# Final RMS norm of a two-block fp32 network: the output's transposes moved among the last products, the norm's factor applied in the copies out

## What was changed

The gain is put on the eight tiles before the norm's factor is known: in the loop of the last updates, VectorE forms YF = X * gain after each pair. `down` calls the new `turned_out` where it called `norm_sums` for the final norm: per tile, two matmuls sum the squares with the squares as the stationary operand, so that the sum of a token lands on the token's partition, and two transposes turn YF into banks 4, 7, 5 and 0. The spread over all partitions is gone. Root and reciprocal work on 128x2, and four copies out of PSUM, two on VectorE and two on ScalarE, multiply by the factor of the partition. The store is four DMAs of 256 KB.

```diff
@@ -158,7 +158,8 @@
 CHUNKS = dict(STAGES)
 
 STAT_BANK = [6, 4, 0, 0, 6, 4, 3, 3, 6, 6, 0, 6, 6]
-ROW_BANK = {1: 4, 3: 0, 5: 4, 7: 3, 8: 6, 9: 6, 10: 6, 11: 6, 12: 6}
+ROW_BANK = {1: 4, 3: 0, 5: 4, 7: 3, 8: 6, 9: 6, 10: 6, 11: 6}
+OUT_BANK = ((4, 7), (5, 0))
 CTX_BANK = {8: 5, 9: 7, 10: 7}
 CTX_DONE = {8: 1, 9: 2, 10: 3}
 ROWS_DONE = {n: i + 1 for i, n in enumerate(ROW_BANK)}
@@ -601,11 +602,12 @@
                 plain(f"out{layer}", d["w_out_2"][layer])
                 gate_up(f"gu{layer}", d["w_gate_up_2"][layer])
                 down(f"dn{layer}", d["w_down_2"][layer])
-            for t in range(2):
-                sp.wait_ge(S("out_ev0"), t + 1)
-                sp.wait_ge(S("out_ev1"), t + 1)
-                sp.dma_start(d["out"][0, P * t:P * t + P, :], OUTS[:, t, :]).then_inc(S("out_dma"), 16)
-            sp.wait_ge(S("out_dma"), 32)
+            for a in range(2):
+                for t in range(2):
+                    sp.wait_ge(S(f"out_ev{t}"), a + 1)
+                    sp.dma_start(d["out"][0, P * t:P * t + P, 512 * a:512 * a + 512], OUTS[:, t, 512 * a:512 * a + 512])\
+                      .then_inc(S("out_dma"), 16)
+            sp.wait_ge(S("out_dma"), 64)
 
 
         @block.gpsimd
@@ -1113,10 +1115,13 @@
 
             root_table()
             squares(lambda k: X[:, k, 0:TX], lambda k: SQ1[:, k, :], lambda k: act.wait_ge(S("xd"), 2 * KT + k + 1))
-            norm_std(12, 2)
-            for t in range(2):
-                act.wait_ge(S("out_tr"), 2 * t + 2)
-                act.activation(OUTS[:, t, 512:], PS[:, 2 * t + 1, :], ACT.Copy).then_inc(S("out_ev1"), 1)
+            act.wait_ge(S("n_ss"), 13)
+            act.activation(STD[:, 0:2], PS[:, 6, 0:2], ACT.Sqrt, scale=1.0 / D, bias=EPSC[:, 0:1]).then_inc(S("n_std"), 1)
+            act.wait_ge(S("n_rt"), 13)
+            act.wait_ge(S("out_tr"), 2)
+            for a in range(2):
+                act.activation(OUTS[:, 1, 512 * a:512 * a + 512], PS[:, OUT_BANK[1][a], :], ACT.Identity, scale=STD[:, 3:4])\
+                   .then_inc(S("out_ev1"), 1)
 
 
         @block.vector
@@ -1732,17 +1737,20 @@
                 for m in range(KT):
                     acc_ready(dve, f"dn{layer}", inst, m, nt)
                     gated_update(acc(m, nt), m, 40, "xd")
+                    if layer == 1 and m % 2:
+                        for k in (m - 1, m):
+                            dve.wait_ge(S("xd"), 2 * KT + k + 1)
+                            dve.tensor_scalar(YF[:, k, :], X[:, k, 0:TX], par("norm_final_2", k), None, ALU.mult).then_inc(S("yf"), 1)
                     if layer == 0 and m == 1:
                         split_w(None, FIRST["qkv1"] + AHEAD - 1)
 
-            dve.wait_ge(S("xd"), 3 * KT)
-            norm_row(12, 2)
-            for k in range(KT):
-                dve.scalar_tensor_tensor(out=YF[:, k, :], in0=X[:, k, 0:TX], scalar=par("norm_final_2", k), in1=rms_row(12),
-                                         op0=ALU.mult, op1=ALU.mult).then_inc(S("yf"), 1)
-            for t in range(2):
-                dve.wait_ge(S("out_tr"), 2 * t + 1)
-                dve.tensor_copy(OUTS[:, t, 0:512], PS[:, 2 * t, :]).then_inc(S("out_ev0"), 1)
+            dve.wait_ge(S("n_std"), 13)
+            dve.reciprocal(STD[:, 2:4], STD[:, 0:2]).then_inc(S("n_rt"), 1)
+            dve.wait_ge(S("n_rt"), 13)
+            dve.wait_ge(S("out_tr"), 2)
+            for a in range(2):
+                dve.tensor_scalar(OUTS[:, 0, 512 * a:512 * a + 512], PS[:, OUT_BANK[0][a], :], STD[:, 2:3], None, ALU.mult)\
+                   .then_inc(S("out_ev0"), 1)
 
 
         @block.tensor
@@ -1854,7 +1862,9 @@
                         if end and (m + 1) % per_bank == 0:
                             b = m // per_bank
                             last.then_inc(S("acc" if m < KT - 1 else "pe_done"), 1)
-                            if b >= lag:
+                            if b >= lag and n_norm == 12:
+                                turned_out(range(per_bank * (b - lag), per_bank * (b - lag + 1)))
+                            elif b >= lag:
                                 norm_sums(n_norm, n_stat(n_norm), squared, range(per_bank * (b - lag), per_bank * (b - lag + 1)))
                     if not end:
                         last.then_inc(S("pe_done"), 1)
@@ -1865,6 +1875,23 @@
                     if inst == 1 and j in (8, 9):
                         taps(0, j - 8)
                 steps(pe, stage, body, tail=2)
+
+            def turned_out(ks):
+
+                for k in ks:
+                    pe.wait_ge(S("n_sq"), KT * 12 + k + 1)
+                    for t in range(2):
+                        last = pe.matmul(PS[:, 6, t:t + 1], SQ1[:, k, t * P:t * P + P], ONES[:, 0:1],
+                                         start=k == 0 and t == 0, stop=k == KT - 1, skip_group_check=True)
+                    if k == KT - 1:
+                        last.then_inc(S("n_ss"), 1)
+                    pe.wait_ge(S("yf"), k + 1)
+                    if k == 4:
+                        pe.wait_ge(S("xd"), 2 * KT + 2)
+                    for t in range(2):
+                        last = pe.transpose(PS[:, OUT_BANK[t][k // 4], k % 4 * P:k % 4 * P + P], YF[:, k, t * P:t * P + P], IDENT[:, :])
+                    if k % 4 == 3:
+                        last.then_inc(S("out_tr"), 1)
 
             def mod_turn(turn=1, bank=5, rows=MROW):
 
@@ -2474,15 +2501,7 @@
                 steps(pe, f"gu{layer}", gate_up2)
                 down(f"dn{layer}", inst, SHI2, SLO2, nt, 10 + 2 * layer, (SQ2, SQ1)[layer])
 
-            norm_sums(12, 2, SQ1, range(6, KT))
-            norm_rows(12)
-            pe.wait_ge(S("xd"), 3 * KT)
-            for t in range(2):
-                for a in range(2):
-                    for k in range(4 * a, 4 * a + 4):
-                        pe.wait_ge(S("yf"), k + 1)
-                        last = pe.transpose(PS[:, 2 * t + a, k % 4 * P:k % 4 * P + P], YF[:, k, t * P:t * P + P], IDENT[:, :])
-                    last.then_inc(S("out_tr"), 1)
+            turned_out(range(6, KT))
 
 
 # ---- launch: one core; inputs and outputs as the reference has them ----
```

## The program it belongs to

```python
x = x + gate2 * swiglu_2(modulate(rms_norm_2(x, norm_ffn), shift2, scale2), w_gate_up, w_down)   # layer 1
return rms_norm_2(x, norm_final)

def rms_norm_2(x, gain):
    y = x * lax.rsqrt(jnp.mean(x * x, axis=-1, keepdims=True) + EPS)
    return y * gain
```

## The kernel as it stood

| what | before |
|---|---|
| median of 3 runs | 1937.15 us (1934.96 to 1940.01) |
| the profiled execution | 1936.27 us, span 1934.5 us |
| busy share of the span | PE 97%, PE weight load 82%, VectorE 52%, ScalarE 41% |
| granted TensorE clock, 1895 to 1925.3 us / 1925.3 to 1931 us | 1.00 / 0.53 |
| PE busy, 1921.4 to 1925.3 us / 1925.3 to 1931 us | 2.03 of 3.90 us / 4.83 of 5.70 us |

### Its profile

How to read it: one execution, slowest core, us unless ns; L and a number is a source line. 1 busy time by engine, 2 the same in 40 slices (tenths; PEclk the granted TensorE clock), 3 DMA queues, 4 the chain that set the end, 5 groups by cost and what they waited for, 6 DMA issues and landing times.

```text
span 1934.5 us, 27669 instructions
## 1 busy us (share of the span) xinstructions
PE 1875.3 (97%) x11404; PEld 1582.2 (82%) x11404; DVE 1004.5 (52%) x1209; ACT 797.0 (41%) x1000; POOL 121.3 (6%) x116
## 2 busy tenths in 40 slices
PE   6999999999998999999999999999999989999998
PEld 5779895788996888767888778888887978988898
DVE  5656575577655436753334422223226585566664
ACT  5434435445445434254323422213225435445543
POOL 3000111300013101000000100000001010000000
PEclk8999999999998999999999999999999999999999
DMA  9996476767442422133224233332355312556651
GB/s 261 304 272 233 140 265 248 230 174 207 182 153 80 134 87 88 55 121 98 94 87 116 80 100 103 87 108 87 122 225 182 125 65 66 189 138 191 188 191 61
DMA packets 296588, 287.02 MB, mean 148 GB/s; under 512 B 8827, under 2 KB 273682, under 8 KB 291371
## 3 DMA queue, kind: packets, MB, share of 16 engines
q1 hardware_dynamic: 294152, 279.88, 45.4%
q0 software_dynamic: 2112, 5.68, 1.0%
q10 hardware_dynamic: 227, 0.06, 0.0%
HBM read 283.07 MB, written 2.38 MB: 148 GB/s over the span
## 4 chain that ended last, share of the span: by engine, by line
PE 88%; DVE 4%; POOL 2%; ACT 2%; issue 1%; DMA 1%; SPq 0%; ACTq 0%; POOLq 0%; DVEq 0%
PE PS L1753 20%; PE PS L1755 19%; PE PS L1754 19%; PE PS L1793 12%; PE PS L1794 6%; PE PS L2366 2%; PE PS L1905 1%; POOL X L648 1%; PE PS L2328 1%; PE PS L2354 1%; POOL SQ L632 1%; DVE WLO L1129 1%; PE PS L2392 1%; PE PS L1920 1%; PE PS L2180 1%
## 5 line engine op out<-in xcount | busy, mean ns | idle before, releaser
L1129 DVE TENSOR_TENSOR WLO<-RAW,WHI 128x2048 fp32r<-128x2048 f32 x210 | 485.3, 2312 | 379.7 <-ACT WHI L700 379.6
L700 ACT ACTIVATE WHI<-RAW 128x2048 fp32r<-128x2048 f32 x210 | 400.6, 1909 | 259.8 <-PE PS L1755 237.6
L1753 PE MATMUL PS<-AHL,WHI 128*128 128x512 f32 (+1 forms) x1424 | 487.7, 342 | 2.9 <-DVE AHL L1236 2.6
L1755 PE MATMUL PS<-AHL,WLO 128*128 128x512 f32 (+1 forms) x1424 | 481.7, 338 | 0.0
L1754 PE MATMUL PS<-AHL,WHI 128*128 128x512 f32 (+1 forms) x1424 | 481.7, 338 | 0.0
L1793 PE MATMUL PS<-AHL,WHI 128*128 128x512 f32 x1056 | 379.6, 404 | 6.0 <-DVE AHL L1236 4.2
L1753 PEld LDWEIGHTS PS<-AHL,WHI 128*128 128x128 f32 x1424 | 270.8, 190 | 37.7 <-issue 6.9
L1794 PE MATMUL PS<-AHL,WLO 128*128 128x256 f32 x1056 | 297.6, 282 | 0.0
L1754 PEld LDWEIGHTS PS<-AHL,WHI 128*128 128x128 f32 x1424 | 270.9, 190 | 29.8 <-issue 1.4
L1755 PEld LDWEIGHTS PS<-AHL,WLO 128*128 128x128 f32 x1424 | 270.7, 190 | 29.0
L1793 PEld LDWEIGHTS PS<-AHL,WHI 128*128 128x128 f32 x1056 | 201.9, 191 | 65.2 <-issue 16.3
(11 more groups left out here) (281 smaller groups left out, 1909.2 us busy)
## 6 DMA issues: line engine op xcount, KB each, us to landing
RAW<-in_w_in_dram SPq DMA_DIRECT2D x98, 512.0 KB, 4.5
RAW<-in_ffn_w_gu_dram SPq DMA_DIRECT2D x88, 512.0 KB, 5.5
RAW<-in_w_gate_up_dram SPq DMA_DIRECT2D x88, 512.0 KB, 4.9
MRAW<-in_w_mod_dram SPq DMA_DIRECT2D x32, 1024.0 KB, 7.1
RAW<-in_ffn_w_down_dram SPq DMA_DIRECT2D x44, 512.0 KB, 4.3
RAW<-in_w_down_dram SPq DMA_DIRECT2D x44, 512.0 KB, 3.9
RAW<-in_w_out_dram SPq DMA_DIRECT2D x24, 512.0 KB, 4.4
RAW<-in_w_o_attn_dram SPq DMA_DIRECT2D x16, 512.0 KB, 3.9
```

The source lines that it names most:

```text
L700: act.activation(WHI[:, c % RING, :], RAW[:, c % RING, :], ACT.Copy).then_inc(S("hi_done"), 1)
L1129: dve.tensor_tensor(WLO[:, c % RING, :], RAW[:, c % RING, :], WHI[:, c % RING, :].bitcast(F32), ALU.subtract)\
L1753: pe.matmul(out, whi, xhi, start=first, stop=False, skip_group_check=shared)
L1755: return pe.matmul(out, wlo, xhi, start=False, stop=last, skip_group_check=shared)
```

## Measured

About level: a run takes 0.2% less time than it did.

The changed kernel takes 1933.03 us (median of 20 runs, 1927.22 to 1937.46) against 1937.04 us (20 runs, 1932.72 to 1940.42): a ratio of 0.998 with a 95% interval of 0.9972 to 0.9987, so 2.5 to 5.4 us less. The forecast of 1933.7 us was 0.7 us off.

The account below looks back on a forecast made before the run. TensorE sets the pace up to the last product, then a serial tail. The last product ends about 2 us later, but the last copy 3.7 us earlier; store effects about cancel, so 3.5 us less: 1933.7 us, range 1930.4 to 1936.8.

Parts of the forecast that it names:

- the work moved ahead isn't free: Among the last products, where TensorE is full: each pair of tiles adds four one-column sums and four transposes, about 1.4 us.
- most transposes: In the serial tail after the last product: most of the sixteen transposes, 4.85 us before, leave it.
- the price of that work: TensorE among the products: about 1.4 us per pair of tiles, where the old sums took 0.36 us.
- a last product 2 us later: TensorE: two pairs of tiles between the products move the last product's end to near 1923.3 us.
- The old sums: TensorE among the products before the change: the sums that the new pair's work replaces, taken as 0.36 us.
- 3.7 us had been said: End of the tail: the last copy was to end near 1927.7 us, 3.7 us earlier than before.
- the third pair: Behind the last product: its sums and transposes run during VectorE's last updates and weightings, to about 1925.0 us.
- the handovers: Tail behind the fourth pair: root and reciprocal with their handovers between engines, 0.4 us.
- the copies: End of the tail: two scaled copies on each of two engines, 1.3 us.
- smaller pieces and more issues cancel out: Final store: four issues of 0.34 us instead of two, each landing some 2.6 us after issue, about no net effect.
- The other side: Sums and transposes cost twice as much between products: about 1940 us; slower by over 0.3% had chance 0.03.
- the clock: TensorE at half clock, as in the old transposes: one of three possible causes of doubled cost; new transposes priced at full clock.

## Looking back

### Why the prediction was right, and which terms were off

**The main cause.** The kernel became 4.0 us faster (1937.04 to 1933.03 us, ratio 0.998, interval 0.9972 to 0.9987) because weighting and turning the output no longer wait for the norm's factor. From the first update of X in the last chunk to the end, the kernel took 18.53 us before and 14.78 us after. The changed kernel with that wait alone put back took 17.96 us for this stretch and 1936.75 us as a whole, no different from before. So 3.14 of the 3.75 us hang on the wait (17.96 us against 14.82 us for the same kernel without it and with the transposes equally behind the products). The scatter between executions of one kernel, 8 to 11 us, is larger than these gains, so the parting rests on the stretch.

The saving, step by step, in us of this stretch:

| step | stretch | saved |
|---|---|---|
| kernel before | 18.53 | |
| sums on the token's partition, no spread, factor in the copies, four stores; turning still behind the factor | 17.96 | 0.57 |
| the same with TensorE kept busy in its waits, so that its clock stays at 1.00 (a single run) | 16.68 | 1.28 |
| turning no longer waits for the factor, transposes behind the last product | 14.82 | 1.86 |
| transposes among the products (the changed kernel) | 14.78 | 0.04, no difference |

The parts hold in this order. The copies can apply the factor only because it lies on the token's partition, so the cut wait was not run with the old norm chain, and what it would bring alone stays open.

**Right: the work moved ahead isn't free.** The prediction charged the sums and transposes among the products in full, because TensorE is full there. With all transposes taken out from among the products and put behind the last one, the kernel took 1932.99 us and the stretch 14.82 us: the place is worth nothing that can be read (0.04 us). What pays is that the transposes don't wait for the factor. The prediction saw that they waited for the whole norm, but it listed the spread, the reciprocal of 64 columns and the transposes as what leaves the tail and didn't say which of these pays. Of "most transposes" half left: eight of sixteen still stand behind the last product, as its own sum had it.

**Mis-sized: the price of that work.** It said about 1.4 us for a pair of tiles and a last product 2 us later. The trace shows 1.24 us: 0.68 us of sums and not 0.95, 0.56 us of transposes and not 0.44. The 0.95 us was the length of the eight records in the timeline, in which their start overlaps the product before them. In the kernel with all transposes behind the products such eight records show both lengths, 0.95 us in the timeline (the first eight) and 0.79 us in the chain of waits (the next eight; the first take as long there):

```profile
1918.82 0.95 PE L1884 MATMUL PS<-ONES,SQ 128*128 128x1 f32 x8
```

```profile
1921.31 0.79 PE PS L1884 x8
```

The old sums cost 0.56 us and not 0.36 us, since the chain has 0.32 us for the first product behind them and 0.12 us for the others:

```profile
1917.37 0.36 PE PS L1920 x16
1917.73 0.32 PE PS L1753
1918.05 0.12 PE PS L1754
```

Counted from the first update, the last product ends after 6.75 us with the change and after 5.37 us without it: 1.38 us later, not 2. The last copy ended 4.49 us earlier (10.94 against 15.43 us after the first update), where 3.7 us had been said. Of these 0.8 us, 0.6 us are the earlier last product. Behind it the third pair took 1.24 us and not 1.7, while the handovers (0.52 us, said 0.4) and the copies (1.41 us, said 1.3) took a little more.

**Mis-sized: the store.** The prediction let smaller pieces and more issues cancel out. In fact the end came 3.84 us after the last copy, against 3.10 us before: 0.74 us given back. It isn't the pieces, for with two stores of 512 KB the stretch was 15.28 us, half a microsecond longer. The copies now end so close together that 1.05 MB has to go out in one run, some 4.3 to 4.5 us from the first issue to the end, and the last copy no longer sets the end. The two errors, 0.8 us one way and 0.7 us the other (of which the forecast had left 0.2 us), nearly cancelled; 3.5 us was forecast, and 3.75 us measured in this stretch. That the forecast came out so close is luck in these two terms.

**The other side didn't come.** Slower would have needed sums and transposes at twice their price, by weight loads, waits or the clock. Among the products the clock stayed at 1.00, two transposes took 0.28 us, and a pair of tiles 1.24 us.

**Named but not priced: the clock.** The prediction named the half clock of the old transposes only as a way to the other side, and priced the new ones at full clock without saying why the clock would hold. The old 4.85 us had two parts. The first seven transposes were paced by VectorE's weightings, 0.40 us each; with the clock held at 1.00 nothing was won there. The last nine took 2.19 us when the clock had fallen to 0.50 ahead of them (in the kernel before with idle matmuls in its waits); with idle matmuls between the first transposes as well they took 1.04 us at 1.00. In the kernel before, TensorE had worked only 2.06 of the 3.93 us ahead of the transposes. The change keeps it at work up to its last transpose, and so gets this back too.

The granted clock has two levels here, 0.50 and 1.00 (1.2 and 2.4 GHz), apart from stretches that hold both. Sixteen transposes in 3.64 us at 0.51 to 0.55 are 0.23 us each, twelve in 1.37 us at 1.00 are 0.11 us each. The Trainium skill, "TensorE: Matmul & The Clock Gate", Part 1, describes the same two states and says that activity releases the throttle. These runs agree: with idle matmuls in TensorE's waits, and nothing else changed, the clock was 1.00 over the sixteen transposes, and 0.51 to 0.55 without them.

### What to carry to other kernels

When a scale factor comes out of a reduction, look for a place behind the slow layout work where it can be multiplied in; here cutting the wait was worth 3.14 us, and moving that work among products of an engine that is full nothing. Price a serial tail from the trace at the clock that the engine will have after its wait, and say which engine paces each half of a group before a slow clock is blamed for it. Once the copies at the end are close together (0.7 us here), the start of the first store sets the end, so let the first piece leave early: four pieces in place of two saved 0.50 us.

### What the runs showed of the hardware

- With four stores the issue of one takes 0.44 us in the median, against 0.34 us for the two of the kernel before; the first byte goes out some 0.8 us after the first issue, and 1.05 MB then moves in some 2.8 us, at 362 to 403 GB/s in windows of 0.3 us.
- Waits of TensorE that look harmless cost the work behind them: eleven idle matmuls ahead of sixteen transposes shortened the end by 1.28 us, although they computed nothing.
- Two sums of 128 tokens with the squares as the stationary operand (four records) take 0.34 us, and two transposes 0.28 us, both between products at a clock of 1.00.
- In the kernel before with idle matmuls in its waits, the clock was 1.00 ahead of the transposes. The stretch of the first seven transposes, 3.23 us with TensorE busy for 2.75 us of it, was still followed by a fall to 0.50; with idle matmuls between them as well (3.10 of 3.24 us busy) it stayed at 1.00.
- In the changed kernel with the wait put back, the clock rose while nothing but transposes ran: over sixteen of them almost without a break (TensorE busy 3.63 of 3.64 us) it was 0.50 at first, 0.86 in the last 0.25 us, and 1.00 in the 0.75 us behind them.
